# Trainium2, one core: the mixer's context side normed and multiplied apart from its latent side, and the inverse's tiles in the scan's order

### What does this kernel compute?

```python
h = modulate_2(x, norm1_g[layer], sh1, sc1)          # x: what the first block left, 256 latents
hc = modulate_2(xc, norm1_g[layer], csh1, csc1)      # xc: the context, an input of the second block
qkv, z, ba, sc_p, fn_u = split_cols(h @ w_in[layer], IN_SIZES)
qkv_c, z_c, ba_c, sc_pc, fn_uc = split_cols(hc @ w_in[layer], IN_SIZES)
...
t_inv = lax.linalg.triangular_solve(a + eye, ..., lower=True, unit_diagonal=True)   # per chunk of 128 tokens
u, w = t_inv @ (v * beta), t_inv @ (kb * exp(g))
def step(s, inp):                                    # the scan over chunks
    v_new = u_i - w_i @ s
    o_i = qg_i @ s + attn_i @ v_new
    s = s * exp(gl_i) + kd_i.T @ v_new
```

### Which lines change?

The norm of the context side (`ctx2`) is taken apart from that of the latents: its squares come behind the odd attention, its sum over the partitions stands on PE in `odd_out`, and its scaling and split are spread over steps 16 to 33 of the first block's second MLP. `mix2` is then a norm of 256 columns with no filler before or behind it. The keys' first three parts are multiplied with the context side (256 columns each), then with the latent side, without filler; the fourth part and the values' parts go over both sides as 512 columns in two segments. `mlp1`'s storage is packed for 256 columns, and `mix_hi`, `mix_lo` lie by sides. ACT and DVE split parts at other places in their programs (`behind`, `late`, `PARTS + 1`). The inverse's tiles are taken in the order 2, 3, 0, 1 (`TILE`), and the first value product of direction 0 stands in front of the last level's last products. (Of the diff, storage of `mlp1` and a few renamed calls are left out.)

```diff
@@ -322,8 +324,10 @@
         Amat = take(4, 512)
         ktok = take(4, 512)
         X = take(4, 512)
-        mix_hi = split_tensor("mix_hi", DC, TOK, at=DC * TOK + 8192)
-        mix_lo = split_tensor("mix_lo", DC, TOK, at=2 * DC * TOK + 8192)
+        mix_at, side_step = DC * TOK + 8192, 4864
+        mix_hi = split_tensor("mix_hi", SIDES, side_step, at=mix_at)
+        mix_lo = split_tensor("mix_lo", SIDES, side_step, at=mix_at + DC * LAT)
+        assert mix_at + side_step >= HID_END["mlp1"] and mix_at + side_step + 2 * DC * LAT <= DC * TOK + 17408
         vtok = [h[:, 2 * t:2 * t + 2, LAT:TOK] for t in range(4)]
         otok = scb.rearrange("p a b -> p (a b)").rearrange("p (a b) -> p a b", b=512)
         decay = take(8)
@@ -461,7 +465,8 @@
 
         MLP_ORDER = {0: [(s, q) for q in range(4) for s in ("up", "down")],
                      1: [("up", 0), ("up", 1), ("down", 0), ("up", 2), ("down", 1), ("up", 3), ("down", 2), ("down", 3)]}
-        NORMS = ["mix0", "mlp0", "mix1", "mlp1", "mix2", "ffn", "final"]
+        CTX2_FROM = 16
+        NORMS = ["mix0", "mlp0", "mix1", "ctx2", "mlp1", "mix2", "ffn", "final"]
 
         def squared(name, n):
             return sem("norm_sq"), DC * NORMS.index(name) + n
...
@@ -471,6 +476,7 @@
 
         STEPS = 4 * (len(LEVELS) - 1)
         ENDS = [slice(0, HALF), slice(HALF, P)]
+        TILE = [2, 3, 0, 1]
         SCAN = {0: [2, 3, 0, 1], 1: [3, 2, 1, 0]}
 
         block = ctx.enter_context(nc.Block())
...
@@ -525,7 +531,7 @@
                     last = mm(b[rows, 0:width], lhsT(k), rhs(k), start=k == 0, stop=k == kc - 1)
                 close(last, tag)
 
-            def linear(name, act, width, before=None, tag=None, blocks=None, only=None):
+            def linear(name, act, width, before=None, tag=None, blocks=None, after=None):
 
                 rows, cols, nb = WEIGHTS[name]
                 m = 0
@@ -535,6 +541,8 @@
                         t = (tag or name, m)
                         product(t, rows // P, lambda k: w[:, k, mi * P:(mi + 1) * P], act, width=width,
                                 before=before if m == 0 else None)
+                        if after:
+                            after(m)
                         m += 1
                     release_block(t)
 
...
@@ -565,9 +573,12 @@
                     if before:
                         before(k, m)
                     wh, wl = w_hi[:, q % PARTS, k - k0, :], w_lo[:, q % PARTS, k - k0, :]
-                    mm(b[:, 0:width], wh, hi(k), start=k == 0, stop=False)
-                    mm(b[:, 0:width], wh, lo(k), start=False, stop=False)
-                    return mm(b[:, 0:width], wl, hi(k), start=False, stop=k == kc - 1)
+                    out = b[:, 0:width]
+                    if sides:
+                        out = out.rearrange("p (s t) -> p s t", t=LAT)
+                    mm(out, wh, hi(k), start=k == 0, stop=False)
+                    mm(out, wh, lo(k), start=False, stop=False)
+                    return mm(out, wl, hi(k), start=False, stop=k == kc - 1)
 
                 for blk in blocks:
                     stream.append([name, blk, None])
...
@@ -925,13 +936,21 @@
             pe.wait_ge(sem("uk_scaled"), 4)
             pe.wait_ge(sem("kr_copied"), MLA_HEADS)
             attention("odd", [("uv", i) for i in range(8)])
+            def ctx2_sum(m):
+                if m == 3:
+                    b = open_group(("ctx2", "ss"))
+                    pe.wait_ge(*summed("ctx2", DC - 2))
+                    mm(b[:, 0:LAT], ones, sq_sum[:, LAT:TOK], start=True, stop=False)
+                    pe.wait_ge(*squared("ctx2", DC))
+                    close(mm(b[:, 0:LAT], ones, sq[:, (DC - 1) % 2, LAT:TOK], start=False, stop=True), ("ctx2", "ss"))
+
             linear("odd_out", lambda k: h[:, k, 0:LAT], LAT,
-                   lambda k: drained(pe, ("odd", "o", k)))
+                   lambda k: drained(pe, ("odd", "o", k)), after=ctx2_sum)
             norm("mlp1", LAT, idle=4)
             mlp(1, LAT, (8, 4))
 
 
-            norm("mix2", TOK, idle=6)
+            norm("mix2", LAT)
             pe.wait_ge(sem("c2_in"), 16)
             def gates_tokens_first():
 
@@ -950,11 +969,54 @@
                         ins = nc.tensor.transpose(b[:, hd * P:(hd + 1) * P], src[:, hd, t * P:(t + 1) * P], ident)
                     close(ins, (name, t))
 
+            def side_part(a, k, side):
+                return a[:, side, k * LAT:(k + 1) * LAT]
+
             def mix_part(width):
-                return dict(hi=lambda k: mix_hi[:, k, 0:width], lo=lambda k: mix_lo[:, k, 0:width], width=width)
-
-            split_linear("in2", [1], tag=lambda m: ("k", m), lead=True, idle=(12, 4),
-                         before=lambda k, m: pe.wait_ge(sem("mix2_lo"), k + 1) if m == 0 else None, **mix_part(TOK))
+                def part(a):
+                    if width == TOK:
...
+                        return lambda k: a[:, :, k * LAT:(k + 1) * LAT]
+                    return lambda k: side_part(a, k, 0)
+                return dict(hi=part(mix_hi), lo=part(mix_lo), width=width)
+
+            def side_first(tag):
+
+                stream.append(["in2", 1, None])
+                opened_parts = []
+                for mi in range(PARTS):
+                    opened_parts.append((next_part(mi * PART * P, PART * P, tag(mi)), open_group(tag(mi))))
+                    q, b = opened_parts[-1]
+                    for k in range(DC):
+                        if mi == 0:
+                            pe.wait_ge(sem("ctx2_lo"), k + 1)
+                        side_triple(q, b, k, 1)
+                for mi, (q, b) in enumerate(opened_parts):
+                    for k in range(DC):
+                        if mi == 0:
+                            pe.wait_ge(sem("mix2_lo"), k + 1)
+                        ins = side_triple(q, b, k, 0)
+                    close(ins, tag(mi))
+                t = tag(PARTS)
+                b = open_group(t)
+                q = next_part(PARTS * PART * P, PART * P, t)
+                out, part = b[:, :].rearrange("p (s t) -> p s t", t=LAT), mix_part(TOK)
+                for k in range(DC):
+                    wh, wl = w_hi[:, q % PARTS, k, :], w_lo[:, q % PARTS, k, :]
+                    mm(out, wh, part["hi"](k), start=k == 0, stop=False)
+                    mm(out, wh, part["lo"](k), start=False, stop=False)
+                    ins = mm(out, wl, part["hi"](k), start=False, stop=k == DC - 1)
+                close(ins, t)
+                stream[-1][2] = len(parts)
+
+            def side_triple(q, b, k, side):
+                out = b[:, side * LAT:(side + 1) * LAT]
+                wh, wl = w_hi[:, q % PARTS, k, :], w_lo[:, q % PARTS, k, :]
+                mm(out, wh, side_part(mix_hi, k, side), start=k == 0, stop=False)
+                mm(out, wh, side_part(mix_lo, k, side), start=False, stop=False)
+                return mm(out, wl, side_part(mix_hi, k, side), start=False, stop=k == DC - 1)
+
+            side_first(lambda m: ("k", m))
+            pe.wait_ge(sem("ctx2_h"), DC)
             w = take_block("in2_ba", 0)
             b = open_group(("ba", "strips"))
             for k in range(DC):
@@ -964,7 +1026,7 @@
             close(ins, ("ba", "strips"))
             release_block(("ba", "strips"))
             split_linear("in2", [2], tag=lambda m: ("v", m), after=lambda m: gates_tokens_first() if m == 0 else None,
-                         **mix_part(TOK))
+                         sides=True, **mix_part(TOK))
             split_linear("in2", [0], tag=lambda m: ("q", m), **mix_part(LAT))
             split_linear("in2", [3], tag=lambda m: ("z", m), **mix_part(LAT))
             tokens_first("vt", vT, "v_silu")
...
                     ada_block()
             tokens_first("kt", kT, "k_unit")
             for t in range(4):
-                half_products(("a", t), lambda hd, e: block(Amat, t, hd, e, e), half_eye, ready=("A_ready", t + 1))
+                half_products(("a", t), lambda hd, e: block(Amat, TILE[t], hd, e, e), half_eye,
+                              ready=("A_ready", TILE[t] + 1))
             for t in range(4):
                 half_products(("tr", t), lambda hd, e: Y[ENDS[e], t, hd, :], half_eye, idle=1, ready=("Y_ready", t + 1))
+            def new_values(d, s):
+                t = SCAN[d][s]
+                if s:
+                    pe.wait_ge(sem("X_ready"), 2 * (s - 1) + d + 1)
+                else:
+                    pe.wait_ge(sem("X0_ready"), d + 1)
+                pe.wait_ge(sem("TT_diag"), 2 * s + d + 1)
+                drained(pe, ("tt", STEPS - 4 + TILE.index(t)))
+                heads(("vn", d, s), lambda hd: TT[d][:, t, hs(hd)], lambda hd: (Xb if s else VN)[d][:, hs(hd)])
+
             for n in range(STEPS + 1):
+                if n == STEPS:
+                    new_values(0, 0)
                 level_step(n)
             for s in range(4):
                 def state_read(tag, d, rows):
```

(162 more changed lines are left out.)

### What did one profiled run look like?

The page is one execution under the profiler, slowest core; times in us unless marked ns, Lnnn a source line. Parts: engine busy times, 40 slices in busy tenths (PEclk is TensorE's granted clock), DMA queues, the critical chain, the costliest instruction groups (busy, mean ns, idle before and its releaser), DMA issues.

```text
span 1743.5 us, 27858 instructions
## 1 busy us (share of the span) xinstructions
PE 1672.7 (96%) x11098; PEld 1333.6 (76%) x11098; DVE 933.7 (54%) x1672; ACT 702.9 (40%) x1283; POOL 199.2 (11%) x239
## 2 busy tenths in 40 slices
PE   5999999999999999999999999989999999999997
PEld 2775446778888888543578999968679899989997
DVE  3444754643434343254846666576668665555454
ACT  3433655341313232233644444455231475344443
POOL 1021443100000001025000000100024300200001
PEclk9999999999999999999999999999999999999999
DMA  9225991222222222342324445323221335344441
GB/s 405 95 97 210 378 376 42 108 97 97 97 97 97 97 97 97 115 166 104 145 89 176 173 189 192 138 109 145 97 97 52 146 146 194 146 163 176 163 158 67
DMA packets 21328, 254.10 MB, mean 146 GB/s; under 512 B 2256, under 2 KB 4560, under 8 KB 5584
## 3 DMA queue, kind: packets, MB, share of 16 engines
q1 hardware_dynamic: 18144, 242.51, 36.9%
q10 hardware_dynamic: 3056, 9.82, 1.5%
HBM read 251.26 MB, written 1.05 MB: 145 GB/s over the span
## 4 chain that ended last, share of the span: by engine, by line
PE 82%; DVE 7%; ACT 4%; DMA 3%; issue 2%; POOL 1%; DVEq 0%; POOLq 0%; ACTq 0%; SPq 0%
PE bank L568 18%; PE bank L570 17%; PE bank L569 17%; PE bank L525 11%; PE bank L625 3%; DMA weights<-in_ada 3%; PE bank L704 3%; PE bank L730 2%; PE bank L1043 2%; DVE w_lo L1809 2%; PE bank L712 2%; PE bank L1016 1%; ACT w_hi L1320 1%; DVE root L1670 1%; PE bank L679 1%
## 5 line engine op out<-in xcount | busy, mean ns | idle before, releaser
L1809 DVE TENSOR_TENSOR w_lo<-weights,w_hi 128x1024 fp32r<-128x1024 f32 (+2 forms) x286 | 332.0, 1169 | 100.4 <-ACT w_hi L1320 97.6
L1320 ACT ACTIVATE w_hi<-weights 128x1024 fp32r<-128x1024 f32 (+2 forms) x286 | 287.9, 1013 | 231.1 <-PE bank L570 227.2
L568 PE MATMUL bank<-h_hi,w_hi 128*128 128x256 f32 (+1 forms) x1024 | 339.5, 332 | 14.2 <-DVE w_lo L1809 7.9
L570 PE MATMUL bank<-h_hi,w_lo 128*128 128x256 f32 (+1 forms) x1024 | 336.0, 328 | 0.0
L569 PE MATMUL bank<-h_lo,w_hi 128*128 128x256 f32 (+1 forms) x960 | 309.3, 322 | 0.0
L568 PEld LDWEIGHTS bank<-h_hi,w_hi 128*128 128x128 f32 x1024 | 192.7, 188 | 40.0 <-issue 19.6
L570 PEld LDWEIGHTS bank<-h_hi,w_lo 128*128 128x128 f32 x1024 | 192.1, 188 | 19.6
L569 PEld LDWEIGHTS bank<-h_lo,w_hi 128*128 128x128 f32 x960 | 180.8, 188 | 15.6
L568 PE MATMUL bank<-mlp_hidden_hi,w_hi 128*128 128x512 f32 (+1 forms) x512 | 174.5, 341 | 0.6 <-DVE w_lo L1809 0.6
L570 PE MATMUL bank<-mlp_hidden_hi,w_lo 128*128 128x512 f32 (+1 forms) x512 | 173.2, 338 | 0.0
L569 PE MATMUL bank<-mlp_hidden_lo,w_hi 128*128 128x512 f32 (+1 forms) x512 | 172.6, 337 | 0.0
(11 more groups left out here) (282 smaller groups left out, 2791.3 us busy)
## 6 DMA issues: line engine op xcount, KB each, us to landing
weights<-in_ada SPq DMA_DIRECT2D x36, 2048.0 KB, 9.6
weights<-in_mlp_up SPq DMA_DIRECT2D x16, 2048.0 KB, 7.6
weights<-in_mlp_down SPq DMA_DIRECT2D x16, 2048.0 KB, 7.6
weights<-in_ffn_in SPq DMA_DIRECT2D x11, 2048.0 KB, 7.6
weights<-in_in SPq DMA_DIRECT2D x8, 2048.0 KB, 7.6
weights<-in_gate SPq DMA_DIRECT2D x6, 2048.0 KB, 7.7
weights<-in_ffn_out SPq DMA_DIRECT2D x8, 1408.0 KB, 6.0
weights<-in_even_in SPq DMA_DIRECT2D x3, 2048.0 KB, 12.9
```

Source lines behind the costliest of these rows:

```text
L568: mm(b[:, 0:width], wh, hi(k), start=k == 0, stop=False)
L570: return mm(b[:, 0:width], wl, hi(k), start=False, stop=k == kc - 1)
L1320: A(split_part(w_hi, q), raw_part(q), ACT.Copy).then_inc(sem("w_hi_ready"), 1)
L1809: V.tensor_tensor(split_part(w_lo, q), raw_part(q), split_part(w_hi, q).bitcast(F32), ALU.subtract)\
```

### What were the times without the change?

| | before |
|---|---|
| time, median of 3 runs | 1746.66 us (1744.7 to 1747.21) |
| the profiled execution: its own time, its span | 1745.26 us, 1743.5 us |
| PE busy, share of the span | 1672.7 us, 96% |
| DVE busy | 933.7 us, 54% |
| ACT busy | 702.9 us, 40% |
| POOL busy | 199.2 us, 11% |
| PE on the chain that ended last | 82% |
| granted TensorE clock, mean | 0.994 |

### What was expected?

The prediction took PE, 96% busy, to bound the kernel. Gains of 13.5 us (hole), 2 (ACT's splits) and perhaps 1 (inverse's tiles), against 1.3 for the context's sums, made 15 us less: 1731.5 us, range 1725 to 1739.

### Faster or slower?

The kernel takes 1722.39 us after the change (median of 4 runs, 1721.44 to 1724.38); the kernel before took 1746.31 us (median of 4 runs, the three above and one more).

The account below looks back on a forecast made before the run.

Parts of the forecast that it names:

- ACT's earlier splits: ACT splitting weight parts earlier should take some 2 us of the other waits for `w_lo`, 14.9 us in all.
- The hole at `mix2`: From the MLP's end to the keys' fourth part, needed products replace filler: 22.0 us instead of 35.5, a gain of 13.5.
- The wait ahead of the fourth part: At the keys' fourth part, the split should be done in time, so its wait goes, inside the 13.5 us.
- The context's sums: The context's two sums on PE in `odd_out` were to cost about 1.3 us.
- The strongest way to a slower kernel: In the MLP, context steps delay `w_lo`: 1 us in each of 18, about 1749.5 us; held unlikely, slower 0.02.
- The inverse's tiles: In the inverse, the new order of the tiles should gain perhaps 1 us.

### Why was the prediction too small?

The kernel became 23.9 us faster, 1746.31 to 1722.39 us, and 15 us were forecast. The main cause of the gain is the stretch around the norm `mix2`, as forecast: 16.2 us of the 23.8 between the two traces. What failed is the size of another term, ACT's earlier splits of the weights.

**The hole at `mix2` (forecast 13.5 us, measured 16.2): right in the main.** The forecast took 35.5 us from the MLP's end to the keys' fourth part and made 22.0 of it, 4.6 until the context's first product and 17.4 of products. It became 20.6 (1125.2 to 1145.84): the context's products started after 3.2 us, and the products took 17.5. The parts of the gain read as follows. Cut to 256 columns, the norm gives the first latent product its input after 7.5 us, where 14.1 were needed; that is read from the traces (the 7.5 us in that of a run with the latent products first), and no run isolated it. The context's products fill what is left: with the latent products put ahead of them PE took 7.1 us more in that stretch, and the kernel 7.7. The wait ahead of the fourth part, 4.6 us with its filler, went as well, but the reason that the forecast gave, that the parts now end one after the other, was not enough: with ACT's and DVE's splits of this projection put back where they were, 1.48 us of waiting returned there and cost 1.6 us. Another 1.3 us came from PE's clock, which the forecast did not count. Before, PE did 1.9 us of filler in the 4.6 us ahead of the fourth part, and was then granted half its clock; a second trace of the kernel before, with the feed-forward's split added, shows 0.56 there (the windows view, PE alone, before):

```profile
1157.20:1160.20 3.00, 3.00 (x7) 0.51 0.76 227
```

After, with no gap ahead of it, the same part starts at the full clock (all five engines):

```profile
1145.80:1148.80 3.00, 3.00 (x15) 2.45 (x14) 2.81 (x5) 1.54 (x2) 0.00 (x0) 1.00 0.81 317
```

The Trainium skill states in "TensorE: Matmul & The Clock Gate", section "What's actually happening", that PE's clock has two levels, 1.2 GHz and 2.4 GHz. The trace agrees, with 0.51 and 1.00 of the full clock for the same part.

**ACT's earlier splits (forecast 2 us, measured about 9): the step that failed.** The forecast said that they "should take some 2 us of the other waits for `w_lo`, 14.9 us in all". Between the traces the last feed-forward gave 6.9 us and the parts of the mixer's projection (`in2`) behind the keys' fourth 2.3; of the 8.9 us by which the forecast fell short, 7.2 are here. With the two lines that make ACT split a part directly behind the feed-forward's silu taken out of the changed kernel it took 1728.54 us, about 7 us more; added alone to the kernel before they brought 7.5 us (1737.71 us). With the splits of the mixer's projection put back the kernel took 1726.96 us, and the trace shows 2.2 us more behind the fourth part, all of what had been gained there. The forecast took a share of a total of waits and did not look at what ACT was doing. In each group of four parts ACT stood 3.01 us behind its silu, waiting for DVE's product, in which it could have split the next part, as the changed kernel does. The split behind that wait made PE late once in each of ten groups. A wait row of 0.45 us cost 0.68 us of the group's period, so even the sum of the waits for `w_lo` in that stage, 5.1 us before and 0.5 after, was less than the gain.

That it is the place and not the number of parts asked ahead, a run shows in which the same call stood behind the wait: 1729.59 us, the whole gain lost. The Trainium skill says the same of the queue in "PSUM — Partial Sum Buffer", section "Engine vs sequencer instructions": the queues of ScalarE, VectorE and GpSimd are strictly first in, first out. The trace agrees; the split waited behind 3.01 us of another engine's work.

**The context's sums (forecast 1.3 us of cost): 0.9 us measured** up to the MLP. **The strongest way to a slower kernel**, that ACT and DVE hold each other up in the MLP steps that carry the context's work, for 1 us in each of 18, came only in small: 1.6 us in all. The forecast had put these steps at nothing, as both engines have room in each part. At four parts PE's start slips by 0.3 us against before, and in DVE's timeline a scaling of the context (L2047) stands directly ahead of the `w_lo` (L1895) that PE waits for. The first of them (timelines of PE and DVE, after):

```profile
987.20 0.36 PE L579 MATMUL bank<-mlp_hidden_hi,w_hi 128*128 128x256 f32 x1 [0.57 <-DVE w_lo L1895]
...
985.44 0.48 DVE L2047 SCALAR_TENSOR_TENSOR slab<-x,gains,root 128x256 f32<-128x256 f32 x1
985.84 1.22 DVE L1895 TENSOR_TENSOR w_lo<-weights,w_hi 128x1024 fp32r<-128x1024 f32 x1
```

That is read from the trace alone; no run took these steps out.

**The inverse's tiles (forecast 1 us): not shown.** The two traces differ by 2.0 us in the stretch of the inverse and the scan, and with the old order put back the trace shows 1.7 us more and the kernel took 1723.76 us. But that stretch varies by 1.4 us among five traces with the new order and by 1.8 us among three with the old one, and part of the 2.0 us is PE's clock: the first value products were granted 0.50 from 1355 to 1358 us in the trace of before, and 1.00 in that of the same kernel with only the feed-forward's split added. So the 2.0 us may be chance as well as gain.

Between the two traces the terms are 16.2 (the hole) + 9.2 (the splits) + 2.0 (the inverse and the scan) - 2.5 (the context's sums and steps) = 24.9 us, less 1.1 us in the first stretch, where PE's clock fell in the profiled execution after and not in that of before.

### What carries over to other kernels?

An engine that works in program order should do what is ready before it waits for another engine. Where a stage repeats, look at one period of the helper engine's timeline and ask what stands behind its longest wait; one moved call gave 7 us here. A wait row can be less than what the wait costs: 0.45 us in the row were 0.68 us of the period. And when work is to fill a hole, measure the hole to its end: here the first chunk's wait was 4.4 us, but the pace of the later chunks made it 7.1.

### What did the runs show of the hardware?

A product whose moving operand is two segments of 256 columns, 4864 elements apart, ran at the pace of one of 512 columns: 0.23 us from start to start, as before the change. Two products of 256 columns with weights of their own took 0.24 us, and the keys' first three parts took 17.5 us by sides against 16.9 us over both (1128.38 to 1145.84 after, 1135.75 to 1152.63 before).

PE's clock after one and the same wait of 3.58 us, at the start of the program, was 1.00 in the profiled execution of before and 0.51 in that of after, which moved the lead by 1.3 us (from -0.1 to 1.2). All eight profiled executions of this case have that wait; the granted clock of the stretch from 38.8 to 41.8 us was 1.00 in two of them, 0.50 to 0.53 in five and 0.76 in one, and which it was did not go with the kernel. So a difference of that size between two traces is told from chance only by going through them stretch by stretch, and by a second trace of the same stretch.
